# Order of the first projections and loads in a hybrid encoder layer on 8 cores

## The chip, the cores and the metric

One Trainium2 chip, 8 cores. One program runs on every core, and no core waits for another: core c works on batch element c // 2 and owns half of its 4096 tokens. The metric is the device time of the slowest core, in microseconds (us); the kernel before takes 1085.01 us (median of three runs).

## The reference, cut to what matters

```python
h = rmsnorm(x, norm1_g)
z = h @ w_in                       # q | k | v | Fourier input | memory q | gates
qa = rmsnorm(na_q.reshape(B, S, 8, 64), na_q_g)      # per head
ka = rmsnorm(na_k.reshape(B, S, 8, 64), na_k_g)
va = na_v.reshape(B, S, 8, 64)                       # no norm
y_na = neighbourhood_attention_2d(qa, ka, va, na_rpb) @ w_na_o
y_f = fourier_mix(f_u) @ w_f
km = rmsnorm(mem_kv[..., :512], mem_k_g); vm = mem_kv[..., 512:]   # mem_kv = rmsnorm(mem) @ w_mem_kv
y_mem = memory_cross_attention(qm, km, vm) @ w_mem_o
x = x + (sig(g_na) * y_na + sig(g_f) * y_f + sig(g_mem) * y_mem) @ w_out
x = x + relu(rmsnorm(x) @ w_ff1) ** 2 @ w_ff2
```

The change touches only how the first lines are ordered: the norm of x, and the projections to q, k and v.

## The kernel before, in words

The program is written out by hand for five instruction streams: the matmul engine (PE), VectorE (DVE), ScalarE (ACT), GpSimd (POOL) and the queue that issues loads (SP). Each runs its own list strictly in order; an instruction starts when the semaphores it names have reached their values. Its first part normalises the tokens and makes keys, queries and values; attention, the Fourier branch, the gates and the feed-forward follow.

**Token blocks.** x comes in 16 blocks of 256 tokens, and the fixed memory tokens are block 5 of 17. A block goes through a chain over four engines. SP loads it into one of three buffers (`load_halves` for blocks 0 and 1, L456; `load_block`, L460). ACT squares it (`token_squares`, L1159; L1162 and L1164 for the halves, L1169 for a whole block). PE adds the squares over the channels with 8 matmuls (`token_sums`, L699, L710). ACT makes the reciprocal root of the sums (`token_rstd`, L1171: a logarithm L1176, an exponential L1178). DVE scales the block in 8 pieces into the array `HT` (`token_scale`, L1437, L1443) and counts each piece in the semaphore `v_h`. Only then can a projection read the block.

**Items.** The projections are the 56 entries of the list `ITEMS`. A value tile `("v", t, 0)` reads half the tokens of block t // 2 with all 512 value columns (PE L762; tiles 0 and 1 are done in column halves, L734); DVE copies its result to bf16 (`take`, L1451). A key or query item `("k", a, hp)`, `("q", a, hp)` reads the 512 tokens of blocks 2a and 2a + 1 for one pair of heads (PE L767) and then needs a norm per head: ACT squares the result (L1185), PE sums it (`head_sums`, L719, issued one item later), ACT makes the reciprocal root (L1193, L1195), DVE scales (L1473). Before item i starts, `project` (L738) waits until all the blocks it reads are scaled:

```python
e.wait_ge(v_h, 8 * blocks_needed(it))
```

The items go through five result banks, so item i also waits until item i - 5 was taken. The memory items `mk` and `mv` (L755, L764) need the memory weights, which POOL loads (L552) after it has seen `v_cw` at 4.

**What sets the order.** PE, ACT and DVE walk the same list. Tables say behind which item the other steps stand: `SUMS_AFTER[i]` names the block whose sums, root and scaling come after item i; `SQ_AFTER[i]` the block that ACT then squares; `CAST_AFTER[i]` the weights that are then cast to bf16. Weights come as f32 in two halves of 256 columns. `cast_w(0)` is for the value weights, 1 for the keys, 2 for the queries; DVE casts the first halves (L1498, semaphore `v_cw`) and both of the queries' (L1501), ACT the second halves of values and keys (L1201, `a_cw`).

**Loads.** `sync_prog` (L450) issues block 0 in halves, the value weights, block 1 in halves, the key weights, block 2; then it waits for the value weights' casts, issues the query weights (they reuse a staging area), and each later block n when block n - 3 is scaled (`v_h` at 8 (n - 2)).

Of the kernel before, what the change touches and what calls it, by code (L numbers as in the profile page):

```python
# [37 lines left out]
def pair_column(i, side):  # L38

    return OCT[side][i // 16][i % 2] + i % 16 // 2  # L40
# [38 lines left out]
NBLK = 17  # L79
# [4 lines left out]
def _mixed(*lists):  # L84

    return [it for its in zip(*lists) for it in its]


def _tb(kind, tb):
    return [(kind, tb, hp) for hp in range(4)]  # L90


def _vt(t0, n=4):
    return [("v", t, 0) for t in range(t0, t0 + n)]


_K1, _Q1, _K2, _Q2, _K3, _Q3 = _tb("k", 1), _tb("q", 1), _tb("k", 2), _tb("q", 2), _tb("k", 3), _tb("q", 3)
ITEMS = (_vt(0) + _tb("k", 0)[:3] + _vt(4, 1) + _tb("k", 0)[3:] + _vt(5, 1) + _tb("q", 0)[:2] + _vt(6, 1) + _tb("q", 0)[2:] + _vt(7, 1)
         + _mixed(_K1, _Q1, _vt(8)) + [("mk", 0, 0), ("mv", 0, 0), ("mk", 0, 2), ("mv", 1, 0)]
         + _mixed(_K2[:2], _Q2[:2], _vt(12, 2)) + _mixed(_K2[2:], _Q2[2:]) + _Q3 + _mixed(_K3[:2], _K3[2:], _vt(14, 2))  # L100
         + [("k", 4, 0), ("k", 4, 2)] + _vt(16, 2))
NORMED = [i for i, it in enumerate(ITEMS) if it[0] in ("k", "q", "mk")]
UNIT = {i: u for u, i in enumerate(NORMED)}
NU1 = len(NORMED)
LAST_MEM = ITEMS.index(("mv", 1, 0))
LAST_Q = ITEMS.index(("q", 3, 3))

SLOTS = [("f", i) for i in range(30)] + [("q", 0), ("f", 30), ("q", 1), ("f", 31)]


SUMS_AFTER = {0: 1, 4: 2, 8: 3, 12: 4, 15: 5, 19: 6, 22: 7, 25: 8, 28: 9, 31: 10, 34: 11, 37: 12, 40: 13, 43: 14, 46: 15, 49: 16}
SQ_AFTER = {3: 2, 7: 3, 10: 4, **{i: n + 1 for i, n in SUMS_AFTER.items() if 4 <= n < NBLK - 1}}
CAST_AFTER = {1: 1, 7: 2}
WU_AFTER = (34, 41)


def h_block(n):

    return n if n < MEM_BLK else n - 1
# [6 lines left out]

BIAS_AT = len(ITEMS) - 4

# [35 lines left out]
def gate_products(G):  # L164

    return 4 * G if G < 3 else 12 + 7 * (G - 3)
# [15 lines left out]
def build():  # L182
# [30 lines left out]
    with st:  # L213
# [4 lines left out]
        def sem(n):  # L218
            return st.enter_context(nc.semaphore(n))
# [163 lines left out]
        a_sq, p_ss, a_ln, a_rs, v_h = sem("a_sq"), sem("p_ss"), sem("a_ln"), sem("a_rs"), sem("v_h")  # L383
# [66 lines left out]
        def sync_prog(e):  # L450
            def load_w(n):
                wi, stage = WORDER[n]
                e.dma_start(out=wst[stage][0], in_=wqkv_d[wi, 0]).then_inc(d_wa[wi], 16)
                e.dma_start(out=wst[stage][1], in_=wqkv_d[wi, 1]).then_inc(d_wb[wi], 16)

            def load_halves(n):  # L456
                e.dma_start(out=xb[n][:, 0:1024], in_=xt_d[n][:, 0:1024]).then_inc(d_xa[n], 16)
                e.dma_start(out=xb[n][:, 1024:2048], in_=xt_d[n][:, 1024:2048]).then_inc(d_x[n], 16)

            def load_block(n):  # L460
                src = memt_d if n == MEM_BLK else xt_d[h_block(n)]
                e.dma_start(out=xb[n % 3], in_=src).then_inc(d_x[n % 3], 16)


            e.dma_start(out=cst[:], in_=cst_d).then_inc(d_cst, 16)
            e.dma_start(out=vec[:], in_=vecs_d).then_inc(d_cst, 16)
            load_halves(0)
            load_w(0)
            load_halves(1)
            load_w(1)  # L470
            load_block(2)
            e.wait_ge(v_cw, 1)
            e.wait_ge(a_cw, 1)
            load_w(2)
            for n in range(3, NBLK):
                e.wait_ge(v_h, 8 * (n - 2))
                load_block(n)
            for i in range(32):
                e.wait_ge(a_x, i + 1)
                for c2 in range(2):  # L480
                    e.dma_start(out=xsc_d[pair_column(i, c2)].rearrange("a j e -> (a j) e"), in_=Xr[i % 4][c2 * 64:(c2 + 1) * 64, :]).then_inc(d_xo[i % 4], 16)
            e.wait_ge(v_pm, 64)
            e.dma_start(out=ftab, in_=tab_d).then_inc(d_tab, 16)
            e.wait_ge(p_o, 64)
            e.dma_start(out=cwf, in_=cwf_d).then_inc(d_cwf, 16)
            for s in range(4):
                e.wait_ge(d_xo[s], 32 * 8)
            e.wait_ge(p_u, 32)
            for a in range(2):
                e.dma_start(out=upper[a * 64:(a + 1) * 64], in_=xsc_d[:, a].rearrange("c (k j) e -> c k (j e)", k=8)).then_inc(d_xt, 16)  # L490
            def load_x(tb):
                for h in range(2):
                    e.dma_start(out=x1[tb][:, :, h * 256:(h + 1) * 256], in_=xt_d[2 * tb + h].rearrange("p (k t) -> p k t", k=8)).then_inc(d_xr[tb], 16)

            def load_x0(lo, hi, done):
                for h in range(2):
                    e.dma_start(out=x1[0][:, lo:hi, h * 256:(h + 1) * 256], in_=xt_d[h].rearrange("p (k t) -> p k t", k=8)[:, lo:hi, :]).then_inc(done, 16)

            e.wait_ge(p_g, gate_products(21))
            load_x0(0, 6, d_xr[0])  # L500
            e.wait_ge(g_ad, 64)
            load_x0(6, 8, d_xr0b)
            e.wait_ge(p_y, 96)
            for tb in range(1, 4):
                load_x(tb)
            for i in range(32):
                tb, d = i // 8, i % 8
                if d % 2 == 1 and i < 30:
                    e.wait_ge(v_f2, 7 * 32 + i + 1)
                    e.dma_start(out=y[tb, :, d - 1:d + 1, :], in_=x1[tb][:, d - 1:d + 1, :]).then_inc(d_y, 16)  # L510
                elif i >= 30:
                    e.wait_ge(v_f2, 7 * 32 + i + 1)
                    e.dma_start(out=y[tb, :, d, :], in_=x1[tb][:, d, :]).then_inc(d_y, 16)
            e.wait_ge(d_y, 17 * 16)


        def gpsimd_prog(e):
# [48 lines left out]
            copy_queries(0, 1)  # L566
            e.wait_ge(p_it, len(ITEMS))
            e.dma_start(out=nabi[1], in_=nabi_d[1]).then_inc(d_nabi[1], 16)
# [129 lines left out]
        def tensor_prog(e):  # L698
            def token_sums(n):  # L699
                out = ps[7][:, (n % 2) * 256:(n % 2) * 256 + 256]  # L700
                if n < 2:
                    e.wait_ge(a_sq, 2 * n + 1)
                else:
                    e.wait_ge(a_sq, n + 3)
                if n >= 1:
                    e.wait_ge(a_ln, n)
                for k in range(8):
                    if n < 2 and k == 4:
                        e.wait_ge(a_sq, 2 * n + 2)
                    ins = e.matmul(out, lhsT=ones, rhs=sq[n % 2][:, k * 256:(k + 1) * 256], start=(k == 0), stop=(k == 7))  # L710
                ins.then_inc(p_ss, 1)

            def head_sums(i):
                u = UNIT[i]
                if u >= 2:
                    e.wait_ge(f_ln, u - 1)
                e.wait_ge(f_sq, u + 1)
                mat = ones if ITEMS[i][0] == "mk" else blk64
                e.matmul(ps[5 + u % 2][:], lhsT=mat, rhs=hsq[u % 2], start=True, stop=True).then_inc(f_s, 1)  # L719
# [55 lines left out]
            for i in range(len(ITEMS)):  # L775
# [4 lines left out]
                if i - 1 in UNIT:  # L780
                    head_sums(i - 1)
                if i in SUMS_AFTER:
                    token_sums(SUMS_AFTER[i])

# [373 lines left out]
        def scalar_prog(e):  # L1158
# [28 lines left out]
            def head_rstd(i):  # L1187
                u, t = UNIT[i], tf[UNIT[i] % 2]
                inv = 1.0 / 128 if ITEMS[i][0] == "mk" else 1.0 / 64
                e.wait_ge(f_s, u + 1)  # L1190
                if u >= 2:
                    e.wait_ge(v_it, NORMED[u - 2] + 1)
                e.activation(out=t, in_=ps[5 + u % 2][:], func=AF.Ln, scale=inv, bias=EPS).then_inc(f_ln, 1)  # L1193
                e.wait_ge(f_ln, u + 1)
                e.activation(out=t, in_=t, func=AF.Exp, scale=-0.5).then_inc(f_ex, 1)  # L1195
# [26 lines left out]
            for i in range(len(ITEMS)):  # L1222
                if i in UNIT:
                    head_squares(i)
                if i - 1 in UNIT:
                    head_rstd(i - 1)
                if i in SUMS_AFTER:
                    token_rstd(SUMS_AFTER[i])
                if i in CAST_AFTER and CAST_AFTER[i] == 1:
                    cast_w(1)  # L1230
                if i in SQ_AFTER:
                    token_squares(SQ_AFTER[i])
                if i >= BIAS_AT:
# [202 lines left out]
        def vector_prog(e):  # L1436
# [68 lines left out]
            for i in range(len(ITEMS)):  # L1505
                if i - 1 in UNIT:
                    take(i - 1)
                if i not in UNIT:
                    take(i)
                if i in SUMS_AFTER:  # L1510
                    token_scale(SUMS_AFTER[i])
                if i in CAST_AFTER:
                    cast_w(CAST_AFTER[i])
                if i in WU_AFTER:
# [418 lines left out]
```

## Time and profile before

| what | us |
|---|---|
| median of 3 runs | 1085.01 (1084.24 to 1085.65) |
| profiled execution, its time | 1083.34 |
| its span on the slowest core (core 5) | 1081.6 |
| spans of the 8 cores | 1079.1 to 1081.6 |
| PE busy | 1034.0 (96% of the span) |
| DVE busy | 741.6 (69%) |
| ACT busy | 560.9 (52%) |

The profile is one execution, seen on the slowest core; times count from the span's start. In a timeline a row gives start, length (both in us), engine, source line, operation, tiles and count; square brackets give how long the engine had been idle just before and which instruction released it. PE's matmuls overlap each other by some 0.16 us, so the length of a group is a little over the distance to the next group.

### The profile page before, as it was taken

The page shows a single profiled execution, that of the slowest core. Times are in us where ns is not written, and L with a number is a line of the kernel's source. Part 1 is how long each engine was busy: PE and PEld are TensorE (multiplying, and loading weights), DVE is VectorE, ACT ScalarE, POOL GpSimd, SP SyncE. Part 2 cuts the span into 40 slices and gives each one's busy share as a digit, 9 for nine tenths or more (in the row PEclk, how much of TensorE's full clock was granted, in tenths as well). Part 3 has the DMA queues.
Part 4 walks back from the last instruction along what each step waited for, and adds up shares of the span by engine and source line. Part 5 has one row for each costly group of instructions (what it writes and reads, how often), then busy time and mean ns, then how long its engine had stood idle before and what let it go on. Part 6 is the DMA issues. An engine that isn't in the chain of part 4 may idle for free.

```text
span 1081.6 us, 19582 instructions; the slowest of 8 cores (1079.1 to 1081.6 us)
## 1 busy us (share of the span) xinstructions
PE 1034.0 (96%) x5502; PEld 503.7 (47%) x5502; DVE 741.6 (69%) x1254; ACT 560.9 (52%) x1028; POOL 318.6 (29%) x407
## 2 busy tenths in 40 slices
PE   3899999999998989999999999999999999999998
PEld 2445456666544543444444444444444444444443
DVE  3577867666666776676766477577777777777777
ACT  3688889999697422333333345334444444444430
POOL 0000154450331286667673200523030404040000
PEclk9999999999999998999999999999999999999999
DMA  8685643553393413040311682204031222222007
GB/s 270 218 218 189 186 81 73 102 104 75 52 234 68 72 20 59 1 79 2 59 21 58 180 171 59 40 2 78 15 64 33 47 40 40 40 40 40 1 13 299
DMA packets 30630, 93.01 MB, mean 86 GB/s; under 512 B 2880, under 2 KB 15296, under 8 KB 24768
## 3 DMA queue, kind: packets, MB, share of 16 engines
q0 software_dynamic: 9376, 40.90, 21.6%
q1 hardware_dynamic: 21152, 50.86, 15.0%
q8 instruction: 50, 0.82, 0.3%
q14 instruction: 52, 0.43, 0.1%
HBM read 117.96 MB, written 12.58 MB: 121 GB/s over the span
## 4 chain that ended last, share of the span: by engine, by line
PE 85%; ACT 6%; issue 4%; DVE 3%; DMA 1%; ACTq 0%; SPq 0%; DVEq 0%
PE ps L1145 20%; PE ps L1074 16%; PE ps L987 12%; PE ps L1038 5%; PE ps L1065 5%; PE ps L801 4%; PE ps L1035 3%; PE ps L1093 3%; PE ps L767 2%; PE ps L826 2%; PE ps L996 2%; PE ps L762 2%; PE ps L839 1%; ACT arena L1274 1%; DMA arena<-w_qkv 1%
## 5 line engine op out<-in xcount | busy, mean ns | idle before, releaser
L1145 PE MATMUL ps<-arena 128*128 128x512 bf16 x1024 | 223.5, 379 | 0.0
L1727 DVE TENSOR_TENSOR arena<-ps,arena 128x512 f32<-128x512 f32 x256 | 173.3, 689 | 44.1 <-DVE arena L1727 29.2
L1074 PE MATMUL ps<-arena 128*128 128x512 bf16 x784 | 171.5, 379 | 0.0
L1145 PEld LDWEIGHTS ps<-arena 128*128 128x128 bf16 x1024 | 100.2, 98 | 120.8
L987 PE MATMUL ps<-arena 128*128 128x512 bf16 x588 | 133.0, 384 | 5.2 <-DVE arena L1626 5.2
L1074 PEld LDWEIGHTS ps<-arena 128*128 128x128 bf16 x784 | 76.7, 98 | 92.5
L1386 ACT ACTIVATE arena<-ps 128x512 f32<-128x512 f32 x28 | 16.7, 597 | 168.0 <-PE ps L1074 168.0
L622 POOL TENSOR_TENSOR arena<-arena 128x512 f32<-128x512 f32 (+1 forms) x64 | 79.2, 1267 | 53.2 <-DVE arena L1651 53.1
L987 PEld LDWEIGHTS ps<-arena 128*128 128x128 bf16 x588 | 57.9, 99 | 76.5 <-issue 8.9
L1651 DVE TENSOR_TENSOR arena<-arena,ps 128x512 f32<-128x512 f32 x96 | 65.4, 685 | 23.2 <-PE ps L1038 12.9
L604 POOL TENSOR_TENSOR arena<-arena 128x512 bf16<-128x512 bf16 x60 | 68.1, 1163 | 27.7 <-PE ps L996 18.4
L1404 ACT ACTIVATE arena<-arena 128x512 bf16<-128x512 f32 x112 | 70.5, 630 | 10.6 <-ACT arena L1399 0.4
L1351 ACT ACTIVATE arena<-ps,vec 128x512 f32<-128x512 f32 x54 | 37.0, 687 | 70.2 <-PE ps L987 52.6
L1274 ACT ACTIVATE arena<-ps 128x512 bf16<-128x512 f32 (+1 forms) x136 | 72.5, 615 | 1.4 <-PE ps L826 1.3
L801 PE MATMUL ps<-arena 128*128 128x512 bf16 x256 | 66.5, 383 | 3.8 <-ACT arena L1285 3.1
L1564 DVE TENSOR_TENSOR arena<-arena 128x1024 bf16<-128x1024 bf16 (+2 forms) x64 | 45.8, 716 | 34.3 <-ACT arena L1274 17.2
L1443 DVE SCALAR_TENSOR_TENSOR arena<-arena,vec 128x256 bf16<-128x256 f32 x136 | 55.5, 480 | 7.8 <-ACT arena L1178 7.7
L1065 PE MATMUL ps<-arena 128*128 128x512 bf16 x256 | 60.2, 379 | 0.0
L767 PE MATMUL ps<-arena 128*128 128x512 bf16 x256 | 59.5, 379 | 0.2
L1038 PE MATMUL ps<-arena 128*128 128x512 bf16 x256 | 58.2, 381 | 0.0
L1399 ACT ACTIVATE arena<-ps 128x512 f32<-128x512 f32 x56 | 32.7, 584 | 28.7 <-PE ps L1074 28.7
L1351 ACT ACTIVATE arena<-arena,vec 128x512 f32<-128x512 f32 x42 | 28.1, 715 | 34.1 <-DVE arena L1639 33.1
(165 smaller groups left out, 1573.7 us busy)
## 6 DMA issues: line engine op xcount, KB each, us to landing
arena<-xT SPq DMA_DIRECT2D x20, 1024.0 KB, 10.4
arena<-w_ff POOLq DMA_DIRECT2D x16, 1024.0 KB, 8.8
y<-arena SPq DMA_DIRECT2D x15, 512.0 KB, 3.3
arena<-w_qkv SPq DMA_DIRECT2D x6, 1024.0 KB, 15.1
arena<-w_gate POOLq DMA_DIRECT2D x12, 512.0 KB, 5.9
arena<-nabias_e POOLq DMA_DIRECT2D x4, 1024.0 KB, 10.4
xscratch<-arena SPq DMA_DIRECT2D x64, 64.0 KB, 2.2
arena<-xscratch SPq DMA_DIRECT2D x2, 2048.0 KB, 28.4
```

The costliest lines, as they stand in the source:

```text
L604: e.tensor_tensor(out=out, in0=x, in1=y, op=op).then_inc(g_gw, 1)
L622: e.tensor_tensor(out=x if pos == 1 else mT[:, dc, tb * 512:(tb + 1) * 512], in0=x, in1=y, op=ALU.add).then_inc(g_ad, 1)
L767: ins = e.matmul(out, lhsT=w, rhs=h_rows(k, 8 * a, 8), start=(k == 0), stop=(k == 7))
L801: ins = e.matmul(out, lhsT=HT[:, k, i:4096:32], rhs=wu[:, k, :], start=(k == 0), stop=(k == 7))
L987: ins = e.matmul(gate_bank(j)[:], lhsT=lhsT[:, k, :], rhs=rhs[:, k, :], start=(start and k == 0), stop=(k == 3), skip_group_check=True)
L1038: ins = e.matmul(branch_bank(j)[:], lhsT=wo[pos][:, k, half * 128:(half + 1) * 128], rhs=att[:, k, tsl], start=(k == 0), stop=(k == 3))
L1065: ins = e.matmul(out_bank(w)[:], lhsT=wout[:, k, d * 128:(d + 1) * 128], rhs=mT[:, k, tb * 512:(tb + 1) * 512], start=(k == 0), stop=(k == 7))
L1074: ins = e.matmul(bank_of(P, j)[:], lhsT=lhsT[:, k, (P % 2) * 128:(P % 2) * 128 + 128], rhs=rhs[:, k, :], start=(start and k == 0), stop=(k ...
L1145: ins = e.matmul(second_bank(i)[:], lhsT=w2s[c % 2][:, fc, d * 128:(d + 1) * 128], rhs=aTb[n % 2][:, fc, (i // 8) * 512:(i // 8) * 512 + 512],
L1274: e.activation(out=PTr[par][:, bi * 512:bi * 512 + ncol], in_=ps[SCORE_BANKS[use % 4]][:, 0:ncol], func=AF.Exp).then_inc(a_e, 1)
L1404: e.activation(out=aTb[n % 2][:, fc, half * 512:half * 512 + 512], in_=t, func=AF.Square).then_inc(a_at, 1)
L1727: e.tensor_tensor(out=x1[tb][:, d, :], in0=second_bank(i)[:], in1=x1[tb][:, d, :], op=ALU.add).then_inc(v_f2, 1)
```

## The change

The list of items is reordered: value tiles 0 to 7 first, then keys of blocks 0 to 3 (items `("k", 0, hp)` and `("k", 1, hp)`), then the queries of those blocks mixed with value tiles 8 to 11. Blocks 2 and 3 are loaded ahead of the key weights, block 3 behind a wait until block 0 is scaled. The sums of block 2 move from behind item 4 to behind item 2, those of block 3 from item 8 to item 5; block 2 is squared after item 1 and block 3 after item 4 (before: 3 and 7); the key weights are cast after item 6 and the query weights after item 12 (before: 1 and 7). From item 28 on the lists are the same.

```diff
-ITEMS = (_vt(0) + _tb("k", 0)[:3] + _vt(4, 1) + _tb("k", 0)[3:] + _vt(5, 1) + _tb("q", 0)[:2] + _vt(6, 1) + _tb("q", 0)[2:] + _vt(7, 1)
-         + _mixed(_K1, _Q1, _vt(8)) + [("mk", 0, 0), ("mv", 0, 0), ("mk", 0, 2), ("mv", 1, 0)]
+ITEMS = (_vt(0) + _vt(4) + _tb("k", 0)[:2] + _K1[:2] + _tb("k", 0)[2:] + _K1[2:]
+         + _mixed(_tb("q", 0), _Q1, _vt(8)) + [("mk", 0, 0), ("mv", 0, 0), ("mk", 0, 2), ("mv", 1, 0)]
...
-SUMS_AFTER = {0: 1, 4: 2, 8: 3, 12: 4, 15: 5, ...
+SUMS_AFTER = {0: 1, 2: 2, 5: 3, 12: 4, 15: 5, ...
-SQ_AFTER = {3: 2, 7: 3, 10: 4, ...
+SQ_AFTER = {1: 2, 4: 3, 10: 4, ...
-CAST_AFTER = {1: 1, 7: 2}
+CAST_AFTER = {6: 1, 12: 2}
...
             load_halves(1)
+            load_block(2)
+            e.wait_ge(v_h, 8)
+            load_block(3)
             load_w(1)
-            load_block(2)
             e.wait_ge(v_cw, 1)
             e.wait_ge(a_cw, 1)
             load_w(2)
-            for n in range(3, NBLK):
+            for n in range(4, NBLK):
                 e.wait_ge(v_h, 8 * (n - 2))
                 load_block(n)
```

The new code is two lines longer, so a line L762 of before is L764 in the changed kernel from `sync_prog` on.

**PE, from value tile 2 on.** L762 (L764 in the changed kernel) is a value tile, L767 (L769) a key or query item, L710 (L712) the sums of a token block, L719 (L721) those of heads. Before:

```order
L762 MATMUL ps<-arena 128x512 x16
L767 MATMUL ps<-arena 128x512 x8
L710 MATMUL ps<-arena,cst 128x256 x8
L767 MATMUL ps<-arena 128x512 x8
L719 MATMUL ps<-arena,cst 128x512
L767 MATMUL ps<-arena 128x512 x8
L719 MATMUL ps<-arena,cst 128x512
L762 MATMUL ps<-arena 128x512 x8
L719 MATMUL ps<-arena,cst 128x512
L767 MATMUL ps<-arena 128x512 x8
L710 MATMUL ps<-arena,cst 128x256 x8
```

With the change:

```order
L764 MATMUL ps<-arena 128x512 x8
L712 MATMUL ps<-arena,cst 128x256 x8
L764 MATMUL ps<-arena 128x512 x24
L712 MATMUL ps<-arena,cst 128x256 x8
L764 MATMUL ps<-arena 128x512 x16
L769 MATMUL ps<-arena 128x512 x16
L721 MATMUL ps<-arena,cst 128x512
L769 MATMUL ps<-arena 128x512 x8
L721 MATMUL ps<-arena,cst 128x512
L769 MATMUL ps<-arena 128x512 x8
L721 MATMUL ps<-arena,cst 128x512
```

The x24 row is tiles 3, 4 and 5, the x16 row behind the second sums tiles 6 and 7. Between the sums of block 2 and tile 4, the first reader of block 2, there were two key items and two head sums; now there is tile 3. Between the sums of block 3 and tile 6, its first reader, stood tile 5, two queries and two head sums; now nothing.

**DVE, from the copy of value tile 1 on.** L1443 (L1445) scales a token block, L1451 (L1453) copies a value tile, L1473 (L1475) scales a key or query item, L1498 (L1500) and L1501 (L1503) cast weights. Before:

```order
L1451 CAST arena<-ps 128x8x64
L1498 CAST arena<-arena 128x8x256
L1451 CAST arena<-ps 128x8x64 x2
L1443 SCALAR_TENSOR_TENSOR arena<-arena,vec 128x256 x8
L1473 SCALAR_TENSOR_TENSOR arena<-ps,vec,arena 128x512 x3
L1451 CAST arena<-ps 128x8x64
L1498 CAST arena<-arena 128x8x256
L1501 CAST arena<-arena 128x8x256
```

With the change:

```order
L1453 CAST arena<-ps 128x8x64 x2
L1445 SCALAR_TENSOR_TENSOR arena<-arena,vec 128x256 x8
L1453 CAST arena<-ps 128x8x64 x3
L1445 SCALAR_TENSOR_TENSOR arena<-arena,vec 128x256 x8
L1453 CAST arena<-ps 128x8x64
L1500 CAST arena<-arena 128x8x256
L1453 CAST arena<-ps 128x8x64
L1475 SCALAR_TENSOR_TENSOR arena<-ps,vec,arena 128x512 x4
L1445 SCALAR_TENSOR_TENSOR arena<-arena,vec 128x256 x8
L1500 CAST arena<-arena 128x8x256
L1503 CAST arena<-arena 128x8x256
```

The key weights' cast moves from before the copy of tile 2 to behind the copy of tile 6; the query weights' casts move behind the scaling of block 4.

**SP, the loads behind the halves of block 1.** L453 and L454 are the two halves of a weight, L462 a token block. Before:

```order
L453 DMA arena<-w_qkv 128x2048
L454 DMA arena<-w_qkv 128x2048
L462 DMA arena<-xT 128x2048
L453 DMA arena<-w_qkv 128x2048
L454 DMA arena<-w_qkv 128x2048
L462 DMA arena<-xT 128x2048 x2
```

With the change:

```order
L462 DMA arena<-xT 128x2048 x2
L453 DMA arena<-w_qkv 128x2048
L454 DMA arena<-w_qkv 128x2048
L453 DMA arena<-w_qkv 128x2048
L454 DMA arena<-w_qkv 128x2048
L462 DMA arena<-xT 128x2048
```

Blocks 2 and 3 now stand ahead of the key weights (the first pair) and of the query weights (the second); the rest of the queue is unchanged.

## Rows read from the trace of the kernel before

**Rows 1.** The page: busy us of each engine, share of the span, instructions.

```profile
PE 1034.0 (96%) x5502; PEld 503.7 (47%) x5502; DVE 741.6 (69%) x1254; ACT 560.9 (52%) x1028; POOL 318.6 (29%) x407
```

**Rows 2.** Timeline of PE, 21 to 90 us.

```profile
21.70 1.04 PE L710 MATMUL ps<-arena,cst 128*128 128x256 bf16 x8
22.58 1.04 PE L734 MATMUL ps<-arena 128*128 128x256 bf16 x8
27.44 5.30 PE L762 MATMUL ps<-arena 128*128 128x512 bf16 x16 [3.83 <-DVE arena L1443]
32.58 1.89 PE L767 MATMUL ps<-arena 128*128 128x512 bf16 x8
34.31 1.04 PE L710 MATMUL ps<-arena,cst 128*128 128x256 bf16 x8
...
40.27 1.89 PE L762 MATMUL ps<-arena 128*128 128x512 bf16 x8 [1.04 <-DVE arena L1443]
...
45.89 1.03 PE L710 MATMUL ps<-arena,cst 128*128 128x256 bf16 x8 [1.79 <-ACT arena L1169]
...
59.26 0.38 PE L719 MATMUL ps<-arena,cst 128*128 128x512 bf16 x1 [0.45 <-ACT arena L1185]
...
62.51 3.62 PE L767 MATMUL ps<-arena 128*128 128x512 bf16 x16
...
88.73 1.91 PE L755 MATMUL ps<-arena 128*128 128x256 bf16 x16
```

**Rows 3.** Timeline of DVE: scaling of block 1, copies and casts.

```profile
23.83 3.26 DVE L1443 SCALAR_TENSOR_TENSOR arena<-arena,vec 128x256 bf16<-128x256 f32 x8 [1.16 <-ACT arena L1178]
27.00 0.69 DVE L1451 CAST arena<-ps 128x512 bf16<-128x512 f32 x1
27.61 1.22 DVE L1498 CAST arena<-arena 128x2048 bf16<-128x2048 f32 x1
30.42 0.69 DVE L1451 CAST arena<-ps 128x512 bf16<-128x512 f32 x1 [1.60 <-PE ps L762]
...
46.34 1.22 DVE L1501 CAST arena<-arena 128x2048 bf16<-128x2048 f32 x1
```

**Rows 4.** Windows of 1 us, PE alone: busy (instructions), granted clock, DMA share, GB/s.

```profile
27.00:28.00 1.00, 0.56 (x3) 1.00 0.97 336
...
29.00:30.00 1.00, 1.00 (x4) 0.50 0.77 262
```

**Rows 5.** Timeline of ACT: root of block 1, block squares, two head norms.

```profile
22.84 0.38 ACT L1176 ACTIVATE arena<-ps 128x256 f32<-128x256 f32 x1 [1.26 <-PE ps L710]
23.31 0.42 ACT L1178 ACTIVATE arena<-arena 128x256 f32<-128x256 f32 x1
26.43 1.91 ACT L1201 ACTIVATE arena<-arena 128x2048 bf16<-128x2048 f32 x1 [2.70 <-DMA arena<-w_qkv]
29.30 1.91 ACT L1169 ACTIVATE arena<-arena 128x2048 bf16<-128x2048 f32 x1 [0.96 <-DMA arena<-xT]
...
58.53 1.07 ACT L1185 ACTIVATE arena<-ps 128x512 bf16<-128x512 f32 x2
59.78 0.60 ACT L1193 ACTIVATE arena<-ps 128x512 f32<-128x512 f32 x1 [0.18 <-PE ps L719]
60.47 0.63 ACT L1195 ACTIVATE arena<-arena 128x512 f32<-128x512 f32 x1
...
72.58 1.89 ACT L1169 ACTIVATE arena<-arena 128x2048 bf16<-128x2048 f32 x1
```

**Rows 6.** Memory weights' issue (timeline of POOL) and DMA view: their time to landing.

```profile
48.20 1.03 POOL L552 DMA_DIRECT2D arena<-w_mem_kv  x1 [47.50 <-DVE arena L1501]
...
arena<-w_mem_kv POOLq DMA_DIRECT2D x1, 2048.0 KB, 26.3
```

**Rows 7.** DMA view: landing time of the block loads issued at 60.73 and 76.10.

```profile
arena<-xT SPq DMA_DIRECT2D x1, 1024.0 KB, 10.6
arena<-xT SPq DMA_DIRECT2D x1, 1024.0 KB, 5.9
```

More of the change, by code:

```diff
@@ L108 @@
 SLOTS = [("f", i) for i in range(30)] + [("q", 0), ("f", 30), ("q", 1), ("f", 31)]
-SUMS_AFTER = {0: 1, 4: 2, 8: 3, 12: 4, 15: 5, 19: 6, 22: 7, 25: 8, 28: 9, 31: 10, 34: 11, 37: 12, 40: 13, 43: 14, 46: 15, 49: 16}
-SQ_AFTER = {3: 2, 7: 3, 10: 4, **{i: n + 1 for i, n in SUMS_AFTER.items() if 4 <= n < NBLK - 1}}
-CAST_AFTER = {1: 1, 7: 2}
+SUMS_AFTER = {0: 1, 2: 2, 5: 3, 12: 4, 15: 5, 19: 6, 22: 7, 25: 8, 28: 9, 31: 10, 34: 11, 37: 12, 40: 13, 43: 14, 46: 15, 49: 16}
+SQ_AFTER = {1: 2, 4: 3, 10: 4, **{i: n + 1 for i, n in SUMS_AFTER.items() if 4 <= n < NBLK - 1}}
+CAST_AFTER = {6: 1, 12: 2}
 WU_AFTER = (34, 41)
```

## Prediction, made before the changed kernel ran

> **What bounds the kernel now.** I read the page first: PE is busy for 1034.0 us of the span [rows 1], so a change in the order of its work counts by the waits that it removes or adds on PE. Then I read PE's timeline in the first part, where the change acts. The reader is to see a few stops there [rows 2]. PE waits 3.83 us before value tile 2 (L762 at 27.44), until DVE has scaled block 1. It waits 1.04 before tile 4 (40.27) for the scaling of block 2, 1.79 before the sums of block 3 (45.89) for ACT's squares, and 0.45 at 59.26 for the squares of a head. After the first of these the timelines of DVE and ACT say what a token block costs between its sums and its first reader, and the windows say what a long wait does to PE's clock.
>
> The one price that decides is the **chain behind the sums of a block**. The sums of block 1 start at 21.70 and the next group of PE starts at 22.58, so they take 0.88. ACT makes the root at 22.84 and 23.31 [rows 5], DVE scales 8 pieces from 23.83 to 27.09 [rows 3], and the value tile starts at 27.44: 27.44 - 22.58 = **4.86 us** in which PE can do only what does not read this block.
>
> A projection takes 34.31 - 32.58 = 1.73 us at full clock [rows 2]. Before, two key items and two head sums stand between the sums of block 2 (34.31) and tile 4, enough for all but 1.04 of the chain.
>
> **What stays.** Up to 27.44 nothing that PE does moves: block 0, the value weights and block 1 are loaded first in both orders. I therefore compare from 27.44 to the start of item 16, which is at 62.51 before [rows 2]. Up to there both orders have projected the same number of tiles and items (value tiles 0 to 7 and eight normed items) and summed the same blocks (up to 5); the head sums differ by one of 0.2, which I leave out. So only stops and clock count. The stops removed are 1.04 + 1.79 + 0.45 = **-3.28**.
>
> **What is added on PE, term by term.**
>
> (a) Tile 4 reads block 2, and behind the sums of block 2 there is only tile 3. The wait is 4.86 - 1.73 = **+3.13**. It could be shorter only if the sums came earlier, but they stand behind tile 2 in PE's list, and tile 2 waits for block 1 until 27.44 as before. The loads are no part of this: block 2 takes the queue place of the first key half, and block 3 that of the second, which landed when ACT's cast began at 26.43; before, block 2 was there at 29.30 [rows 5]. Block 3 is issued only when block 0 is scaled, which is before the sums of block 1 at 21.70 [rows 2]; a lone block takes 5.9 [rows 7], so it is there by 28 at the latest, and its squares are needed only behind tile 5.
>
> (b) Tile 6 reads block 3, and behind the sums of block 3 there is nothing but tile 6. The wait is the whole chain, **+4.86**.
>
> (c) The key weights are cast on DVE behind the copy of tile 6, and PE has only tile 7 meanwhile. Copy 0.61 to the next start, cast 1.22 [rows 3], some 0.6 for the hand-overs at both ends: 2.4 - 1.73 = **+0.7**. The weights themselves land after the two blocks. 26.43 and 29.30 are the landings of 1 MB each, one behind the other [rows 5], so two more halves land by about 26.4 + 2 x 2.9 = 32, against a cast at some 50: hidden by over 15 us.
>
> (d) **The clock.** After the wait of 3.83 us the granted clock fell from 1.00 to 0.50 [rows 4], the lower of the two levels (1.2 GHz), and tiles 2 and 3 took 32.58 - 27.44 = 5.14 instead of 3.46: a loss of 1.68. This stays. Behind the waits of 1.04 and 1.79 the groups have their full-clock lengths (1.03 for the sums at 45.89, as for those at 34.31). The wait of (b) is longer than 3.83, so I charge 1.68 once more. The wait of (a), 3.13, lies between; it is nearer to 3.83 than to 1.79, so I charge it too: **+3.4** in all, with 1.7 as the lower bound. The Trainium skill, TensorE: Matmul & The Clock Gate, in its section on oscillation, says that a wait between bursts of matmuls, if long, makes the next burst start at half rate, each time anew. By that rule (d) stands as it is; by the rows alone the sum could be 1.7 less.
>
> (e) Items 8 to 15 are eight normed items in a row, with blocks 4 and 5 among them. From start to next start ACT needs for an item 0.53 (square), 0.69 and 0.5 (root), and for a block 1.8 for squares and 0.8 for the root [rows 5]: 8 x 1.72 + 2 x 2.6 = 19.0. PE needs 8 x (1.73 + 0.21) + 2 x 0.88 = 17.3. ACT is the longer one by **+1.7**. The bounds are 0.5 (ACT's backlog ends within PE's remaining value tiles) and 3.5 (the query weights' casts, which now stand on DVE behind the scaling of block 4, hold item 16 as well).
>
> (f) POOL loads the memory weights when the query weights are cast. Before that is at 47.56 [rows 3], issue at 48.20, and they land after 26.3 us [rows 6], at 74.5, against their first use at 88.73 [rows 2]: 14.2 us to spare. Now the casts end some 2 us before item 16, at about 71, and the weights land at about 97.5. With the sum of (a) to (e) their first use is at about 99. So this load keeps no margin, but costs nothing by itself at the duration measured. Token blocks under it take longer: block 7, issued at 60.73, took 10.6 where a lone one took 5.9 [rows 7], landing 1.2 before ACT squares it at 72.58 [rows 5]. Now blocks 8 and 9 take that place, while the items run at the same pace. I charge **+1.0**, between 0 and 2.5.
>
> The sum is 3.13 + 4.86 + 0.7 + 3.4 + 1.7 + 1.0 - 3.28 = **+11.5 us**. Behind item 28 the order is the same, and what POOL and SP load later waits for steps of this part, so all of it moves along; I know of no work with a fixed time that would take it back. The profiled execution took 1083.34 us, 1.7 below the median; with the change I expect 1094.8 there, and **1096.5** as the median.
>
> **The rivals.**
>
> *The memory weights become a wait.* For: no margin in (f), and a load that took 26.3 us with other loads beside it. Against: the same three blocks run beside it as before. With (f) the first use is at about 100, so from 29 us to landing on PE waits for each further us; at 32 to 34 it is +3 to +5 more: 1099.5 to 1101.5.
>
> *The cheap case.* The clock stays up after (a), and (e) and (f) hide: 11.5 - 1.7 - 1.2 - 1.0 = +7.6, or a little less: 1091.5 to 1093.5. For: the rows do not show a wait of 3.13. Against: ACT's sum in (e).
>
> *Faster.* If the loads, not the chain, held tile 4 and the sums of block 3, then block 2, landing at least 3 us earlier (by 26.43 against 29.30), and block 3 would remove the stops of 3.28 and add none: 1085.0 - 3.3 = 1081.7. It decides at one point: block 2 would have to be scaled before tile 3 ends, at about 33, so its sums would have to be issued before 28.2. In PE's list they follow tile 2, whose copy starts at 30.42 [rows 3]. Much speaks against it.
>
> *No change.* The order is as stated, but later waits of PE shrink by as much: 1085. All of PE's idle time is some 47 us (1081.6 less 1034.0 [rows 1]), and no later wait that I read hangs on a fixed time.
>
> **How the numbers follow.** Forecast (1093.5 to 1099.5) 0.66; memory weights late 0.17; cheap case 0.10; no change 0.04; faster 0.03. The range goes from 1091.5 to 1101: it leaves out no change, faster and the outer part of the late weights, some 0.13. A difference of 0.2% (2.2 us) is about what a measurement of this kernel can tell from none; slower by more than that has 0.66 + 0.17 + 0.10 = 0.93, within it 0.04, faster 0.03.
>
> **What would show it.** PE's timeline should have a wait of about 3 us at value tile 4 and of nearly 5 us at tile 6, both released by DVE's scaling, a short one at the first key item, released by DVE's cast, and none before the sums of block 3. The granted clock should be at half after the wait at tile 6, and after that at tile 4. Item 16 should start near 73, the first memory item near 100, and the shift should then stay to the end. Wrong it would be if tile 4 or 6 started without a wait, if the clock held after both, or if PE stood at the memory item for more than 2 us.

## The result, and the profile after

The changed kernel takes 1094.89 us (median of 4 runs) against 1084.62 before: the ratio is 1.0093, with a 95% interval of 1.0073 to 1.0112. One of its four runs was disturbed (1273.27): the median counts it (without it, it is 1094.25), the ratio does not. The profiled execution took 1094.17 us, its span on the slowest core (now core 4) is 1092.4, and the eight cores have 1088.8 to 1092.4. The mean of the eight spans is 1091.0, against 1080.1 before: +10.9.

The page of the changed kernel: PE's work is the same (the trace of this run lacks some records, hence the smaller count), so its share fell by waits.

```profile
PE 1029.0 (94%) x5396; PEld 503.9 (46%) x5502; DVE 742.4 (68%) x1254; ACT 560.1 (51%) x1028; POOL 319.2 (29%) x407
```

The timeline of PE in the changed kernel, from value tile 2 to the first memory item (L712 sums of a token block, L721 of heads, L764 value tile, L769 key or query item, L757 memory item):

```profile
27.50 0.58 PE L764 MATMUL ps<-arena 128*128 128x512 bf16 x1 [3.83 <-DVE arena L1445]
...
30.87 1.06 PE L712 MATMUL ps<-arena,cst 128*128 128x256 bf16 x8
31.77 1.89 PE L764 MATMUL ps<-arena 128*128 128x512 bf16 x8
36.72 5.30 PE L764 MATMUL ps<-arena 128*128 128x512 bf16 x16 [3.07 <-DVE arena L1445]
41.86 1.04 PE L712 MATMUL ps<-arena,cst 128*128 128x256 bf16 x8
47.66 1.16 PE L764 MATMUL ps<-arena 128*128 128x512 bf16 x3 [4.76 <-DVE arena L1445]
...
53.02 3.61 PE L769 MATMUL ps<-arena 128*128 128x512 bf16 x16
...
62.97 0.38 PE L721 MATMUL ps<-arena,cst 128*128 128x512 bf16 x1 [0.50 <-ACT arena L1187]
...
68.93 0.38 PE L721 MATMUL ps<-arena,cst 128*128 128x512 bf16 x1 [1.03 <-ACT arena L1187]
...
77.42 0.38 PE L721 MATMUL ps<-arena,cst 128*128 128x512 bf16 x1 [1.50 <-ACT arena L1187]
...
100.14 0.38 PE L721 MATMUL ps<-arena,cst 128*128 128x512 bf16 x1 [0.50 <-ACT arena L1187]
100.63 1.91 PE L757 MATMUL ps<-arena 128*128 128x256 bf16 x16
```

Up to tile 2 little has changed on this core (27.50 against 27.44 in [rows 2]). Then come the two new waits, 3.07 us at tile 4 and 4.76 us at tile 6, both released by DVE's scaling; the stops of 1.04 and 1.79 in [rows 2] are gone. Four stops at head sums follow, 3.53 us together, all released by ACT's squares. The first memory item starts at 100.63 instead of 88.73.

The timelines of ACT (L1178 is the first step of the root) and DVE show what ended the two waits and when the last query cast is done:

```profile
32.08 0.38 ACT L1178 ACTIVATE arena<-ps 128x256 f32<-128x256 f32 x1 [6.50 <-PE ps L712]
43.05 0.38 ACT L1178 ACTIVATE arena<-ps 128x256 f32<-128x256 f32 x1 [8.27 <-PE ps L712]
...
33.08 3.26 DVE L1445 SCALAR_TENSOR_TENSOR arena<-arena,vec 128x256 bf16<-128x256 f32 x8 [1.22 <-ACT arena L1180]
...
44.04 3.25 DVE L1445 SCALAR_TENSOR_TENSOR arena<-arena,vec 128x256 bf16<-128x256 f32 x8 [1.22 <-ACT arena L1180]
...
70.92 1.22 DVE L1503 CAST arena<-arena 128x2048 bf16<-128x2048 f32 x1
```

Both scalings start when ACT has made the root, and ACT stands idle (6.50 and 8.27 us) until PE's sums are there. It had squared block 2 from 23.69 and block 3 from 32.88: the data were ready, the sums were not issued. 41.86 + 0.87 = 42.73 is the end of the sums of block 3, 47.66 the start of tile 6: 4.93 us, where [rows 2] give 4.86 for block 1.

The windows of PE on core 4 (busy, instructions, granted clock, DMA share, GB/s):

```profile
31.00:33.00 2.00, 2.00 (x15) 1.00 1.03 315
38.00:41.00 3.00, 3.00 (x9) 0.50 1.01 303
41.20:43.00 1.80, 1.70 (x12) 1.00 0.93 332
48.00:51.00 3.00, 2.78 (x8) 0.50 0.59 183
51.40:54.00 2.60, 2.53 (x12) 1.00 0.34 139
```

The clock falls to its lower level once after each of the two waits on this core, and comes back. Tiles 4 and 5 take 41.86 - 36.72 = 5.14 us for what takes 3.46 at full clock; tiles 6 and 7 take 53.02 - 47.66 = 5.36.

The load of the memory weights, from POOL's timeline and the DMA view (size, time to landing), and ACT's squares of block 8:

```profile
72.77 1.04 POOL L554 DMA_DIRECT2D arena<-w_mem_kv  x1 [72.07 <-DVE arena L1503]
...
arena<-w_mem_kv POOLq DMA_DIRECT2D x1, 2048.0 KB, 27.7
...
97.59 1.91 ACT L1171 ACTIVATE arena<-arena 128x2048 bf16<-128x2048 f32 x1 [0.58 <-DMA arena<-xT]
```

72.77 + 27.7 = 100.5: the weights land as the first memory item is due (100.63). The last row is a token block for which ACT waited 0.58 us while that load ran; the stop of 0.50 at 100.14 comes behind it.

### The profile page after: what moved, and what is told of

It is laid out like the page before. It is cut to its first block, busy times and chain, and to the rows that moved or that the text cites. A ratio compares the mean times of both kernels' runs of the same rounds, so it can differ in the third digit from the quotient of the medians.

```text
span 1092.4 us, 19476 instructions; the slowest of 8 cores (1088.8 to 1092.4 us)
## 1 busy us (share of the span) xinstructions
PE 1029.0 (94%) x5396; PEld 503.9 (46%) x5502; DVE 742.4 (68%) x1254; ACT 560.1 (51%) x1028; POOL 319.2 (29%) x407
## 4 chain that ended last, share of the span: by engine, by line
PE 80%; ACT 6%; issue 5%; DVE 4%; DMA 3%; SPq 1%; ACTq 0%; POOL 0%; DVEq 0%; POOLq 0%
PE ps L1147 20%; PE ps L1076 15%; PE ps L989 12%; PE ps L1040 5%; PE ps L803 4%; PE ps L1067 3%; DMA arena<-xT 3%; PE ps L769 3%; PE ps L1037 3%; PE ps L1095 3%; PE ps L764 2%; PE ps L998 2%; PE ps L828 2%; DVE arena L1445 1%; ACT arena L1276 1%
## 5 line engine op out<-in xcount | busy, mean ns | idle before, releaser
L1147 PE MATMUL ps<-arena 128*128 128x512 bf16 x1005 | 222.5, 379 | 1.0
L1076 PE MATMUL ps<-arena 128*128 128x512 bf16 x767 | 170.6, 379 | 0.9
L989 PE MATMUL ps<-arena 128*128 128x512 bf16 x575 | 131.6, 383 | 5.9 <-DVE arena L1628 5.2
L803 PE MATMUL ps<-arena 128*128 128x512 bf16 x238 | 62.3, 382 | 6.7 <-ACT arena L1287 2.6
L1445 DVE SCALAR_TENSOR_TENSOR arena<-arena,vec 128x256 bf16<-128x256 f32 x136 | 55.4, 480 | 7.6 <-ACT arena L1180 7.5
L1067 PE MATMUL ps<-arena 128*128 128x512 bf16 x251 | 59.5, 379 | 0.3
L769 PE MATMUL ps<-arena 128*128 128x512 bf16 x248 | 59.1, 379 | 0.6
L1040 PE MATMUL ps<-arena 128*128 128x512 bf16 x252 | 57.5, 379 | 0.2
L764 PE MATMUL ps<-arena 128*128 128x512 bf16 x124 | 34.2, 423 | 12.5 <-DVE arena L1445 11.7
## 6 DMA issues: line engine op xcount, KB each, us to landing
arena<-nabias_e POOLq DMA_DIRECT2D x4, 1024.0 KB, 10.7
```

What stands on the lines that cost most here:

```text
L769: ins = e.matmul(out, lhsT=w, rhs=h_rows(k, 8 * a, 8), start=(k == 0), stop=(k == 7))
L803: ins = e.matmul(out, lhsT=HT[:, k, i:4096:32], rhs=wu[:, k, :], start=(k == 0), stop=(k == 7))
L989: ins = e.matmul(gate_bank(j)[:], lhsT=lhsT[:, k, :], rhs=rhs[:, k, :], start=(start and k == 0), stop=(k == 3), skip_group_check=True)
L1040: ins = e.matmul(branch_bank(j)[:], lhsT=wo[pos][:, k, half * 128:(half + 1) * 128], rhs=att[:, k, tsl], start=(k == 0), stop=(k == 3))
L1067: ins = e.matmul(out_bank(w)[:], lhsT=wout[:, k, d * 128:(d + 1) * 128], rhs=mT[:, k, tb * 512:(tb + 1) * 512], start=(k == 0), stop=(k == 7))
L1076: ins = e.matmul(bank_of(P, j)[:], lhsT=lhsT[:, k, (P % 2) * 128:(P % 2) * 128 + 128], rhs=rhs[:, k, :], start=(start and k == 0), stop=(k ...
```

## The experiments

My theory was that of the prediction: the time is lost because too little stands between a block's sums and its first reader on PE, with the lower clock after the waits and ACT's backlog on top. The main rival was that the loads do it: the key weights land later, and the block loads wait in SP's queue. Each time is compared with runs of the kernel before on the same chip; 1084.4 to 1085.1 is before's median throughout. For the first part I also give the start of the first memory item as a mean over the eight cores (its first row on each core): 88.5 before, 99.3 with the change, +10.8. Of this, 0.7 is there at the start of tile 2 already (26.9 and 27.7 in the mean), which no step of the change explains: with the loads of before (e2_order) it is 28.0. The cause of these 0.7 stays open.

**The loads alone (e1_loads).** The kernel before, with the load order of the change:

```diff
             load_halves(1)
-            load_w(1)
             load_block(2)
+            e.wait_ge(v_h, 8)
+            load_block(3)
+            load_w(1)
...
-            for n in range(3, NBLK):
+            for n in range(4, NBLK):
```

> The loads alone: the order of work of before, with the loads of the change (blocks 2 and 3 ahead of the key weights). Theory (the chain behind the sums of blocks 2 and 3 is exposed by the new order of items; the loads cost nothing): the time stays near before. The key weights' casts still stand behind item 1 and now wait for weights that land some 6 us later (about 29 and 32), which holds block 2's squares on ACT and moves the sums of block 2 by 1 to 3 us: 1085.5 to 1088. Rival (the loads cause the loss: key and query weights come too late): most of the 10 us shows here, 1092 or more.

Measured: 1088.65 us, ratio 1.0037 (1.0024 to 1.0049). Slower than the theory's range by 0.7, far from the rival's 1092. ACT's timeline and PE's in this run show why it costs anything:

```profile
33.46 1.91 ACT L1203 ACTIVATE arena<-arena 128x2048 bf16<-128x2048 f32 x1 [9.14 <-DMA arena<-w_qkv]
35.28 1.89 ACT L1171 ACTIVATE arena<-arena 128x2048 bf16<-128x2048 f32 x1
```

```profile
37.45 1.87 PE L712 MATMUL ps<-arena,cst 128*128 128x256 bf16 x8 [3.45 <-ACT arena L1171]
```

ACT stands for 9.14 us at the cast of the key weights, which now land late, and block 2's squares, whose data are long there, stand behind that cast. PE waits 3.45 us for them, and the sums then take 1.87 us, as at the lower clock; I had counted neither that nor a wait of over 3 us. In the change the casts stand later, so this cost does not arise there.

**The order of work alone (e2_order).** The change, with the load order of before:

```diff
             load_halves(1)
-            load_block(2)
-            e.wait_ge(v_h, 8)
-            load_block(3)
             load_w(1)
+            load_block(2)
...
-            for n in range(4, NBLK):
+            for n in range(3, NBLK):
```

> The order of work alone: items, sums, squares and casts of the change, with the loads of before (key weights ahead of block 2, block 3 behind the query weights). Theory: the loss stays, since it is made by what stands between a block's sums and its first reader; block 2 lands at 29.3, so its squares end at 31.2 and the sums of block 2 wait about 1 us behind tile 2, part of which the wait at tile 4 gives back: 1095 to 1097. Rival (the loads cause the loss): back to 1085 to 1087.

Measured: 1097.67 us, ratio 1.0121 (1.0107 to 1.0134), just above the theory's range. The loss stays and grows by 2.8 us. So the loads are not the cause, and in the change they help. PE's timeline on the slowest core (core 5) shows where:

```profile
32.88 1.03 PE L710 MATMUL ps<-arena,cst 128*128 128x256 bf16 x8 [1.54 <-ACT arena L1169]
```

The sums of block 2 now wait for its squares, which wait for the load: 1.7 us in the mean of the eight cores, where about 1 was expected. The wait at tile 4 gives back 1.0 of it, and on five cores the clock, down since about tile 2, stays down for some 10 us.

**The sums earlier (e3_sums).** The change, with the sums of blocks 2 and 3 and the squares that they need moved up, and nothing else:

```diff
-SUMS_AFTER = {0: 1, 2: 2, 5: 3, 12: 4, ...
-SQ_AFTER = {1: 2, 4: 3, 10: 4, ...
+SUMS_AFTER = {0: 1, 1: 2, 3: 3, 12: 4, ...
+SQ_AFTER = {0: 2, 1: 3, 10: 4, ...
```

> The change, with the sums of block 2 one item earlier (behind item 1, where PE stands idle for 3.8 us before tile 2 anyway) and those of block 3 two items earlier (behind item 3), their squares each behind the item that makes this possible. Items, loads and casts are those of the change. Theory: the chain of block 2 then runs beside tiles 2 and 3 and the wait at tile 4 (3.07) goes; at tile 6 some 1.3 of 4.76 is left; the clock falls at most once in this part: minus 6.5 for the waits and minus 1.7 to 3.4 for the clock, 1085 to 1088. If the block loads beside the memory weights then hold PE, up to 1089. Rival (the run of eight normed items and the late memory weights cost the 10 us): 1093 or more.

Measured: 1084.08 us, ratio 1.0001 (0.9991 to 1.0010): all of the loss is gone, 0.9 below the theory's range. PE's timeline on its slowest core (core 2):

```profile
26.59 1.87 PE L712 MATMUL ps<-arena,cst 128*128 128x256 bf16 x8 [2.16 <-ACT arena L1171]
28.68 4.08 PE L764 MATMUL ps<-arena 128*128 128x512 bf16 x15 [0.22 <-issue]
32.59 1.04 PE L712 MATMUL ps<-arena,cst 128*128 128x256 bf16 x8
33.47 3.62 PE L764 MATMUL ps<-arena 128*128 128x512 bf16 x16
38.39 3.61 PE L764 MATMUL ps<-arena 128*128 128x512 bf16 x15 [1.31 <-DVE arena L1445]
...
66.75 0.38 PE L721 MATMUL ps<-arena,cst 128*128 128x512 bf16 x1 [1.50 <-ACT arena L1187]
```

The sums of block 2 lie in the idle time before tile 2. Tiles 4 and 5 (at 33.47) follow without a wait, and tile 6 waits 1.31 as expected. The first memory item starts at 88.6 in the mean, 10.7 earlier than in the change. This is more than the early sums take from the change's own loss, since the head stops of 0.50, 1.03 and 1.50 are still there on every core. The difference comes from the wait before tile 2, which the kernel before has too: the sums lie in it, and on four of the eight cores the clock no longer falls behind it (tiles 2 and 3 take 3.61 there).

**Work in the waits (e4_fill).** The change, with matmuls whose results are not used:

```diff
+FILL_AFTER = {3: 9, 5: 18}
...
                 if i in SUMS_AFTER:
                     token_sums(SUMS_AFTER[i])
+                if i in FILL_AFTER:
+                    for k in range(FILL_AFTER[i]):
+                        e.matmul(ps[5][:], lhsT=ones, rhs=HT[:, k % 8, 0:512], start=True, stop=True)
```

> The change, with added matmuls whose results are not used: 9 of 512 columns behind tile 3 and 18 behind the sums of block 3, into a bank that is free there, so that PE is busy in most of the two waits. Theory (the two waits cost also by the lower clock after them, one or two times more than before): the waits' ends stay where DVE's scaling puts them, the granted clock stays at its upper level after both, and the time falls by 1.7 to 3.4 against the change: 1091.5 to 1093.5. Rival (the clock's fall costs nothing here, since DVE and ACT set the pace of what follows): 1094.5 to 1095.5. If the added matmuls run at the lower clock and outlast a wait: above 1095.

Measured: 1094.21 us, ratio 1.0088 (1.0074 to 1.0102), 0.7 below the change: between the theory's range and the rival's, and by the time alone not to be told from the change. PE's timeline and windows of its slowest core (core 1; L765 is the value tile here):

```profile
36.62 3.61 PE L765 MATMUL ps<-arena 128*128 128x512 bf16 x16 [1.10 <-DVE arena L1449]
...
45.90 3.61 PE L765 MATMUL ps<-arena 128*128 128x512 bf16 x16 [0.91 <-DVE arena L1449]
49.87 3.61 PE L770 MATMUL ps<-arena 128*128 128x512 bf16 x16 [0.35 <-DVE arena L1504]
...
97.76 0.38 PE L722 MATMUL ps<-arena,cst 128*128 128x512 bf16 x1 [1.46 <-ACT arena L1191]
```

```profile
36.80:40.20 3.40, 3.40 (x18) 1.00 1.03 359
46.00:50.00 4.00, 3.65 (x17) 1.00 0.82 231
...
335.00:355.00 20.00, 15.93 (x57) 0.83 0.43 87
```

The clock does what was expected: it stays up behind both waits, tile pairs 4, 5 and 6, 7 take 3.61 instead of 5.30, the first key item (L770) waits 0.35 for its cast, and the first memory item starts at 97.1 in the mean, 2.2 us earlier than in the change. The rows of the change give the same price: 1.7 us at tiles 4 and 5 on three cores, 1.4 to 1.7 at tiles 6 and 7 on all eight, 2.2 in the mean.

The time gains less. The items come sooner here, the loads do not: four cores stop for 0.39 to 1.46 us at the last head sums before the first memory item (1.46 on the slowest, above), because ACT's squares waited for a token block, and core 6 then stands 0.83 us for the memory weights themselves. Later, near 345, the clock of the slowest core is down for longer than that of the change's slowest core (0.83 in this window, 0.91 there), as on two others in this run. The mean of the eight spans is only 0.6 below the change's (1090.4 against 1091.0). So the clock's price in the first part is shown, 2.2 us in the mean; that the timed runs lost the rest in these places too is only argued, from the one profiled execution.

**Block 4 and the query casts earlier (e7_block4).** The change, with ACT's and DVE's idle time used for block 4:

```diff
-SUMS_AFTER = {0: 1, 2: 2, 5: 3, 12: 4, ...
-SQ_AFTER = {1: 2, 4: 3, 10: 4, ...
-CAST_AFTER = {6: 1, 12: 2}
+SUMS_AFTER = {0: 1, 2: 2, 5: 3, 8: 4, ...
+SQ_AFTER = {1: 2, 4: 3, 6: 4, ...
+CAST_AFTER = {6: 1, 8: 2}
```

> The change, with the steps of block 4 and the query weights' casts moved ahead into the time in which ACT and DVE stand idle: squares behind item 6 (10), sums, root and scaling behind item 8 (12), casts behind item 8 (12). Items, loads and the places of blocks 2 and 3 are those of the change, so the waits at tiles 4 and 6 stay. Theory (ACT's backlog in the run of eight normed items costs 1.7 to 3 us and the late memory weights 0 to 1): the head stops of 0.50, 1.03 and 1.50 fall to about 0.5 in sum, the memory weights land some 4 us before their first use: minus 2 to 3.5 against the change, 1091.5 to 1093. Rival (all of the loss is the two waits and the clock, and what ACT is late is caught up behind item 16 anyway): no difference, 1094.5 to 1095.5.

Measured: 1089.97 us, ratio to before 1.0052 (1.0038 to 1.0066): 4.9 below the change, more than expected. PE's timeline on its slowest core (core 7) and the memory weights:

```profile
53.33 1.89 PE L769 MATMUL ps<-arena 128*128 128x512 bf16 x8 [0.35 <-DVE arena L1500]
...
74.82 0.38 PE L721 MATMUL ps<-arena,cst 128*128 128x512 bf16 x1 [0.43 <-ACT arena L1187]
...
97.07 1.91 PE L757 MATMUL ps<-arena 128*128 128x256 bf16 x16
```

```profile
63.39 1.03 POOL L554 DMA_DIRECT2D arena<-w_mem_kv  x1 [62.69 <-DVE arena L1503]
...
arena<-w_mem_kv POOLq DMA_DIRECT2D x1, 2048.0 KB, 21.2
```

Of the four head stops (3.53 us) one of 0.43 is left, and the memory weights land at 84.6, 12 us before their use. The first memory item starts at 95.7 in the mean, 3.55 earlier than in the change. The spans' mean fell by 3.8 (1087.2 against 1091.0); the slowest core gained more, and in this run only one core has the lower clock behind the wait at tile 4, where the change had three. Of the 3.55, 0.2 is there at tile 6 already and is the clock's, so ACT's backlog and the late loads cost some 3.3 us, not the 2.7 of the sum's (e) and (f).

**Before's items, with early loads and early sums (e5_mix).** The earlier results point to a version that takes only the loads from the change and moves the sums and casts to suit them:

```diff
-SUMS_AFTER = {0: 1, 4: 2, 8: 3, 12: 4, 15: 5, 19: 6, ...
-SQ_AFTER = {3: 2, 7: 3, 10: 4, ...
-CAST_AFTER = {1: 1, 7: 2}
+SUMS_AFTER = {0: 1, 1: 2, 3: 3, 11: 4, 14: 5, 19: 6, ...
+SQ_AFTER = {0: 2, 1: 3, 8: 4, ...
+CAST_AFTER = {2: 1, 6: 2}
...
             load_halves(1)
-            load_w(1)
             load_block(2)
+            e.wait_ge(v_h, 8)
+            load_block(3)
+            load_w(1)
```

> The items of before (keys and queries between the value tiles) with the loads of the change and the early sums: block 2 behind item 1, block 3 behind item 3, block 4 behind item 11, block 5 behind item 14; squares behind items 0, 1 and 8; key weights cast behind item 2, query weights behind item 6. Theory (only what stands between a block's sums and its first reader counts, and the early loads allow the sums to go into the idle time before tile 2): the stops of before at tile 4 and at the sums of block 3 (2.8) and the head stop (0.45) go, a wait of 1 to 1.5 for the key weights' cast before the first key item comes; minus 3 to 5.5 against before: 1079 to 1082. Rival (the early loads cost what e1_loads showed, 4 us, wherever the sums stand): 1085 to 1088.

Measured: **1078.88 us**, ratio to before 0.9942 (0.9929 to 0.9955): faster than both kernels, and 0.1 below the range that was expected. PE's timeline on its slowest core (core 0):

```profile
27.14 1.03 PE L712 MATMUL ps<-arena,cst 128*128 128x256 bf16 x8 [2.17 <-ACT arena L1171]
29.02 3.40 PE L764 MATMUL ps<-arena 128*128 128x512 bf16 x15 [0.85 <-DVE arena L1445]
...
34.45 3.61 PE L769 MATMUL ps<-arena 128*128 128x512 bf16 x16 [1.17 <-DVE arena L1500]
...
85.13 1.91 PE L757 MATMUL ps<-arena 128*128 128x256 bf16 x16
```

The one long wait before tile 2 (3.83 in [rows 2]) is now cut by the sums, tiles 2 and 3 run at full clock (3.40, one record missing, instead of 5.30; so on four of the eight cores), and the first key item waits 1.17 for its cast, as expected.

**Five value tiles ahead (e6_five).** The same tables and loads as e5_mix, with other items:

```diff
-ITEMS = (_vt(0) + _tb("k", 0)[:3] + _vt(4, 1) + _tb("k", 0)[3:] + _vt(5, 1) + _tb("q", 0)[:2] + _vt(6, 1) + _tb("q", 0)[2:] + _vt(7, 1)
+ITEMS = (_vt(0, 5) + _tb("k", 0)[:2] + _vt(5, 1) + _tb("k", 0)[2:] + _vt(6, 1) + _tb("q", 0)[:2] + _vt(7, 1) + _tb("q", 0)[2:]
```

> As e5_mix, but with five value tiles ahead of the first keys, so that the key weights' cast has tile 4 as cover. Theory: the wait before the first key item goes as well; 1078.5 to 1081.5, the same as e5_mix or up to 1.5 below it. Rival: as for e5_mix, 1085 to 1088.

Measured: 1079.19 us, ratio 0.9943 (0.9929 to 0.9958): not to be told from the previous one. The wait for the key cast is gone, but on its slowest core (core 3) stops of 0.32, 0.24 and 1.26 us follow, at head sums and before a value tile.

**The early sums without the early loads (e8_late).** The version of 1078.88 us (e5_mix) with the load order of before, by the same hunk as in e2_order:

```diff
-            load_block(2)
-            e.wait_ge(v_h, 8)
-            load_block(3)
             load_w(1)
+            load_block(2)
```

> e5_mix with the loads of before: key weights ahead of block 2, block 3 behind the query weights; items, sums, squares and casts as in e5_mix. Theory (the early loads are what allows the early sums): block 2 lands at 29.3 and is squared by 31.2, so the sums of block 2, which stand ahead of tile 2, hold tile 2 until about 32 instead of 28; block 3 lands at 38 and is squared by 40, which holds the sums of block 3 by 2 more; with a longer stretch at the lower clock plus 8 to 11 against e5_mix: 1087 to 1090. Rival (the gain of e5_mix is the place of the sums alone): 1079 to 1081.

Measured: 1088.63 us, ratio 1.0039 (1.0026 to 1.0051), 9.8 above it. PE's timeline on its slowest core (core 7):

```profile
33.03 1.87 PE L710 MATMUL ps<-arena,cst 128*128 128x256 bf16 x8 [9.39 <-ACT arena L1169]
...
42.35 1.03 PE L710 MATMUL ps<-arena,cst 128*128 128x256 bf16 x8 [2.15 <-ACT arena L1169]
```

Sums that come before their data hold everything behind them, 9.39 and 2.15 us. So the gain needs the early loads. That it also needs the early sums is not tested by itself: e1_loads has the early loads alone and loses 4.2 us, but there the early key cast stands in the way.

## Why the prediction came out as it did

The forecast was 1096.5 us, slower by 11.5; the result is 1094.89, slower by 10.3. The mechanism and the sign were right, and e2_order, e3_sums and e1_loads show it: the loss goes with the place of the sums and not with the loads; some 3.3 us of it go with ACT's backlog and the late memory weights (e7_block4). By the terms of the sum:

- **Stops removed**, -3.28: the three stops are gone, as foreseen.
- **(a) and (b)**, 3.13 and 4.86: 3.07 and 4.76 idle. From start to start, as the forecast had them, they cost 36.72 - 31.77 - 1.73 = 3.22 and 4.93. A row's idle time is some 0.16 shorter than such a cost, and the sum mixed the two: in this measure the stops removed are some 3.8, not 3.28. Moving the sums alone (e3_sums) took away the first, all but 1.31 of the second, and the whole loss.
- **(c)**, 0.7 for the key cast: mis-sized. The wait is 0.26 to 0.35 on five of the eight cores, and 0.35 on all eight in e4_fill, where the clock is up. The slowest core shows none: its tile 7 began at the lower clock and covered the cast. I had priced that cover at full clock while charging the lower clock for the same tiles.
- **(d)**, 3.4 for the clock: right for the slowest core, where tiles 4 to 7 took 10.5 instead of 6.9. On the other cores it is less. All eight have the lower clock behind the wait of 4.76, but only three of eight (cores 2, 3 and 4) behind the one at tile 4, so the mean is 2.2 (e4_fill). Charging the shorter wait was a guess: it held for the slowest core and two others, not for five. The rule of the Trainium skill (TensorE: Matmul & The Clock Gate, on oscillation) held for the longer wait on every core, but not each time for the shorter one. Nor did each burst start at half rate: on core 4 the granted clock is still 1.00 from the start of tile 4 (36.72) to 37.5.
- **(e)**, 1.7 up to item 16: the stops of 0.50 and 1.03 are 1.53. The backlog did not end there: a stop of 1.50 followed behind item 17, which the sum did not hold. Before has a stop of 0.35 there, so the term was 1.0 too small, the largest miss.
- **(f)**, 1.0: the block under the memory weights' load (0.50 at the head sums) and 0.27 before the memory item. The margin of that load was mis-sized: 1.5 to 2.5 us were foreseen (97.5 against 99 to 100), almost none was left (100.5 against 100.63), since it was issued later (72.77) and took 27.7 us.
- Together, on the slowest core: 3.07 + 4.76 + 3.58 (c and d, tiles 4 to 7) + 1.53 + 2.27 - 3.63 (the 3.28 and a stop of 0.35 behind item 17 in the trace of before) = 11.6, against 100.63 - 27.50 - (88.73 - 27.44) = 11.8 measured up to the first memory item, from tile 2 on. That the forecast's 11.5 comes so near is luck in part: (e) was 1.0 too small, (c) and (f) together 0.9 too large.

Why the time rose by less than 11.8: that figure sets the slowest core with the change (4) against the slowest before (5). In the mean of the eight cores the first memory item comes 10.8 later and the spans are 10.9 longer, so the shift stays to the end, as forecast. Core 4, where the clock fell behind both new waits, had the shortest span before (1079.1) and has the longest now (+13.3); core 5, the slowest before, rose by 8.6. In two further runs of the changed kernel core 1 and core 0 were the slowest, and core 4 had 1089.0 and 1091.2. The sum was added to the slowest core's time as if one core stayed the slowest.

Of the rivals, the late memory weights came to their edge in the change, and became a wait on one core only when the items came sooner (0.83 in e4_fill). Half of the cheap case occurred, on five cores: the clock stayed up after (a); but (e) and (f) did not hide. No change and faster did not occur.

## What to carry to other kernels

A step that prepares data for the matmul engine through other engines (here ACT and DVE) had the same length each time, 4.9 us; what counts is how much matmul work stands between the step that starts it and the first reader. Moving the start up into an idle time pays, but needs the data there: with the items of before, early loads alone lost 4.2 us, early sums with late loads lost 3.6, and both early, with the casts moved to suit, gained 6.1. And an instruction that waits for a load (the key cast on ACT) holds all that stands behind it on its engine, however ready.

## What was not expected of the hardware

The waits at tile 4 were much alike on the eight cores, and yet the granted clock fell behind three of them (3.06 to 3.07 us) and stayed up behind five (2.68 to 3.05). Behind the wait of 4.76 it fell on all eight; behind that of 3.83 before tile 2 on seven of eight, where in the kernel before it fell on all. The three cores moved by 11.0 to 13.3 us for this change, the other five by 8.6 to 11.8: which core is the slowest depends in part on the clock.

The load of the memory weights took 26.3, 27.7 and 21.2 us in three kernels ([rows 6], the change, e7_block4) for the same 2 MB. That the loads beside it make the difference is likely, but no run shows it.
